# A two-layer pooling and latent-attention decoder: squares, normed chunks and running sums emitted one at a time between attention matmuls; meta tokens through a small tile

## The chip, the cores and the metric

The kernel runs on all 8 NeuronCores of one Trainium2 chip. Each core computes two of the 16 sequences and shares nothing with the others. The metric is the device time of the slowest core, in microseconds (us). A core has five instruction queues that run beside each other, each strictly in its own order: TensorE (PE, with its weight loads shown apart as PEld), VectorE (DVE), ScalarE (ACT), GpSimd (POOL) and SyncE (SP). Here POOL and SP do hardly more than issue DMA transfers: POOL those of the weights (fp32 in memory, cast to bf16 on the way), SP the others.

## The reference

```python
N_META, D_MODEL, SEQ, DEPTH, POOL_WINDOWS = 16, 1024, 2048, 2, (2, 4, 8, 16)
def hybrid_layer(h, ...):
    hn = rmsnorm(h, g_mix)
    u, c_q, c_kv, k_rope, gate_a, gate_b = jnp.split(hn @ w_in, IN_OFFSETS, axis=-1)
    a = pool_mixer(u, pool_w, pool_scale)          # trailing-window means of u, minus u, then 4 small matmuls
    q = (rmsnorm(c_q, q_norm_g) @ w_uq)            # 16 heads, 64 plain + 32 rotary columns
    kv = (rmsnorm(c_kv, kv_norm_g) @ w_ukv)        # 16 heads, 64 key + 64 value columns
    b = mla_attention(...)                         # causal, with one rotary key for all heads
    merged = sigmoid(gate_a) * (a @ w_pa) + sigmoid(gate_b) * (b @ w_pb)
    h = h + merged @ w_o
    hn = rmsnorm(h, g_ffn)
    return h + (silu(hn @ w_gate) * (hn @ w_up)) @ w_down
def reference(x, meta_tokens, ...):
    h = concatenate([meta_tokens for each sequence, x])     # 16 meta tokens come first
    for i in range(DEPTH): h = hybrid_layer(h, ...)
    return rmsnorm(h, final_norm_g)[:, N_META:]
```

## The kernel before

Activations lie transposed: features on the 128 partitions, tokens along the free dimension. The 2064 tokens of a sequence are six blocks of 344 (`BLK`), a block has eight chunks of 128 features (`KC`), and two blocks make a span, the unit of the token-wise work. A core has 12 spans (2 sequences, 2 layers, 3 each). The tile `h` holds two blocks of the fp32 stream, `nx` two blocks of squares or normed values in bf16, `zb` the latents, `U` (a part of the tile `sb_act`) the pooling input of a span, `hn` and `bx` what the token work reads.

**How the order is made.** The Python program emits every instruction into the queue of its engine, with the semaphore waits that follow from the buffers (`Buf`) it reads and writes. `weave` takes two lists of units (a cost and a function) and merges them by the share of their cost already emitted; a unit `("gap", x)` holds the second list back until x ns of the first list's cost have passed. Beside them is a queue `bg` of small pieces. After each unit with a cost above 0, `bgrun(1 + len(bg) // 12)` takes one or more pieces from it; `flush()` takes all.

**The stages.** (1) `first_latents(0)` alone: for each block of sequence 0 the RMS norm, then four groups of eight matmuls (`z_unit`) and two small norms. (2) `attention(0, 0)`, the attention of sequence 0 in layer 0, woven with `first_latents(1)`, the same for sequence 1, and with the start of span 0 (`pre`). (3) to (5) the three other attentions, each woven with the token work of three spans (`tokens`). (6) the token work of the last three spans, alone.

**The norm of a block** in `first_latents` is `sums(i)`: eight Squares on ACT from `h` into `nx`, then `norm_fin`, which emits eight matmuls with a matrix of ones (`ps<-sb_nx,sb_ones`), Ln and Exp on ACT (`sb_rstd`), and returns eight DVE operations `scalar_tensor_tensor` (`sb_nx<-sb_h,sb_smalls,sb_rstd`), which `sums` emits in a row; then the store to `nS` and the load of block i + 2. `sums(i + 1)` is emitted before the z units of block i. The copies `sb_zb<-ps` take the z units out of PSUM on DVE.

**The attention** walks over (head, query block, key tile). A step emits the value matmuls of the tile three back, the score matmul, and one Exp on ACT (`sb_pt<-ps`). The projections of the next head stand between the steps: the query part leaves PSUM on DVE in two operations (`sb_qh<-ps`, L378 and L354), key and value parts on DVE in attention (0, 0) and on ACT in the others. Projections and all token work share three PSUM banks in turn (`dps`); scores have three others, values two.

**The turn** between two spans (`turn_units`): two norms through `bg` (18 pieces, of which two store and load), eight `u_units` groups of matmuls whose results ACT copies into `U`, and for each of the four pooling groups `pool(g)`, five DVE operations (four where no count correction is due): a scan over 688 tokens, a copy of the last sum, the difference into `yT`, a copy of the halo (`sb_halo`). Then four `a_units`, which multiply `yT` by `poolw` and leave PSUM on DVE (`sb_act<-ps,sb_smalls`, L364). `Buf`s of `U` are cells of 344 columns, while a group has 704, so neighbouring groups share a cell: an ACT copy into group g + 1 waits for whatever was emitted before it on group g.

Meta tokens: `load_h` of block 0 writes the first 16 columns of `h` by a DMA from `metaT` [1024, 16], runs of 64 bytes, beside the DMA of `x`.

## Time and profile before

| | us |
|---|---|
| median of 3 runs (lowest, highest) | 5045.38 (4922.98, 5624.58) |
| the profiled execution | 4920.01 |
| its span on the slowest core (of 4894.5 to 4918.5) | 4918.5 |
| busy in it: PE, DVE, ACT, POOL | 4444.1, 2175.1, 2294.5, 206.2 |
| the chain that ended last: PE, DVE, ACT, issue, DMA | 80%, 8%, 5%, 4%, 2% |
| mean granted TensorE clock, of full speed | 0.968 to 0.972 on the eight cores |

The profile is of one execution, on the slowest core. Busy time of PE is modelled, and matmuls overlap, so 90% is not 90% of its peak. The chain is followed back from the last instruction, at each step to what released it; its shares say which engine's work the end hangs on. A row of the timeline gives the start, the duration, the engine, the line, the operation with its output and input, how many were merged, and in brackets how long the engine was idle before it and what ended that. The line is that of a helper, so tiles tell operations apart.

### The profile page before, as it was taken

How to read it: one execution, taken by the hardware profiler on the slowest of the kernel's cores; microseconds unless marked ns; L12 is line 12 of the kernel's file. 1: busy time of each engine (PE TensorE's matmuls, PEld its weight loads, DVE VectorE, ACT ScalarE, POOL GpSimd, SP SyncE). 2: the span in 40 equal slices, each digit the busy share in tenths (PEclk: the TensorE clock that was granted, in tenths of full speed). 3: DMA queues.
4: the chain of work that ended last, by engine and by line, in shares of the span. 5: the costliest groups of instructions: out<-in, count | busy, mean ns of one | idle time of the engine just before them, and what ended most of it. 6: DMA issues, size and time to landing. Idle time of an engine off the chain costs nothing.

```text
span 4918.5 us, 108453 instructions; the slowest of 8 cores (4894.5 to 4918.5 us)
## 1 busy us (share of the span) xinstructions
PE 4444.1 (90%) x38386; PEld 2927.7 (60%) x38888; DVE 2175.1 (44%) x4543; ACT 2294.5 (47%) x4989; POOL 206.2 (4%) x392
## 2 busy tenths in 40 slices
PE   3677899999989979999999989899999998989998
PEld 1344556656656646656656656566666665656565
DVE  3655644254354344444444434434435434434343
ACT  3567755454455455455455445444545543122221
POOL 0000000000000000000000000000000000000000
PEclk8899999999999999999999999999999999999999
DMA  5210254655554554554554464455455456576655
GB/s 133 69 48 25 57 97 94 102 125 100 97 127 90 97 126 96 102 130 93 106 133 88 93 135 87 96 97 127 88 98 122 82 108 142 111 146 116 149 105 103
DMA packets 157562, 508.66 MB, mean 103 GB/s; under 512 B 20592, under 2 KB 98544, under 8 KB 131312
## 3 DMA queue, kind: packets, MB, share of 16 engines
q0 software_dynamic: 56640, 348.51, 40.0%
q1 hardware_dynamic: 98320, 153.05, 9.6%
q8 instruction: 328, 5.37, 0.5%
q14 instruction: 194, 1.59, 0.1%
q10 hardware_dynamic: 2080, 0.13, 0.0%
HBM read 782.64 MB, written 67.50 MB: 173 GB/s over the span
## 4 chain that ended last, share of the span: by engine, by line
PE 80%; DVE 8%; ACT 5%; issue 4%; DMA 2%; DVEq 0%; ACTq 0%; POOL 0%; SPq 0%; POOLq 0%
PE ps L343 80%; ACT sb_pt L351 2%; DMA sb_wb<-wst 1%; DVE sb_nx L357 1%; DVE sb_zb L361 1%; DVE sb_h L357 1%; ACT L351 1%; ACT sb_nx L351 1%; ACT sb_sg L351 1%; DMA sb_h<-metaT 1%; DVE sb_qh L378 1%; ACT sb_rstd L351 1%; DVE sb_qh L354 1%; DVE sb_hn L357 0%; DVE sb_act L357 0%
## 5 line engine op out<-in xcount | busy, mean ns | idle before, releaser
L343 PE MATMUL ps<-sb_hn,sb_wb 128*128 128x344 bf16 x12288 | 2015.0, 313 | 111.9 <-DVE sb_sg L357 28.2
L351 ACT ACTIVATE sb_pt<-ps 128x512 bf16<-128x512 f32 (+4 forms) x2624 | 1299.4, 530 | 881.8 <-PE ps L343 869.9
L343 PEld LDWEIGHTS ps<-sb_hn,sb_wb 128*128 128x128 bf16 x12288 | 1185.3, 99 | 730.8 <-issue 137.6
L343 PE MATMUL ps<-sb_act,sb_wb 128*128 128x344 bf16 x6528 | 1030.3, 309 | 18.2 <-DVE sb_h L357 12.1
L343 PEld LDWEIGHTS ps<-sb_act,sb_wb 128*128 128x128 bf16 x6528 | 628.4, 98 | 338.4 <-issue 25.8
L343 PEld LDWEIGHTS ps<-sb_vh,sb_pt 128*128 128x128 bf16 x9792 | 584.5, 98 | 372.5 <-issue 180.9
L343 PE MATMUL ps<-sb_vh,sb_pt 128*128 128x65 bf16 x9792 | 733.3, 194 | 74.9 <-ACT sb_pt L351 58.6
L343 PE MATMUL ps<-sb_qh,sb_kh 128*128 128x16 bf16 (+4 forms) x3261 | 780.1, 289 | 1.1 <-issue 1.1
L357 DVE SCALAR_TENSOR_TENSOR sb_sg<-sb_sg,ps 128x344 f32<-128x344 f32 x528 | 270.7, 513 | 725.3 <-ACT sb_sg L351 678.0
L351 ACT ACTIVATE sb_sg<-ps 128x344 f32<-128x344 f32 x576 | 263.4, 457 | 604.0 <-PE ps L343 593.9
L357 DVE SCALAR_TENSOR_TENSOR sb_h<-ps,sb_h 128x344 f32<-128x344 f32 x384 | 197.4, 515 | 666.3 <-PE ps L343 665.5
L357 DVE SCALAR_TENSOR_TENSOR sb_eab<-sb_eab,ps 128x344 f32<-128x344 f32 x384 | 196.5, 512 | 461.9 <-PE ps L343 231.3
L384 POOL DMA_DIRECT2D sb_wb<-wst x368 | 195.1, 530 | 3806.7 <-PE ps L343 3805.5
L351 ACT ACTIVATE sb_eab<-ps 128x344 f32<-128x344 f32 x384 | 175.0, 457 | 355.2 <-PE ps L343 211.4
L354 DVE TENSOR_TENSOR sb_act<-sb_sg,ps 128x344 bf16<-128x344 f32 x528 | 269.9, 511 | 157.5 <-PE ps L343 137.3
L351 ACT ACTIVATE sb_nx<-sb_h 128x344 bf16<-128x344 f32 x480 | 225.6, 488 | 217.5 <-DVE sb_h L357 212.7
L343 PEld LDWEIGHTS ps<-sb_qh,sb_kh 128*128 128x128 bf16 x3648 | 283.3, 97 | 18.6 <-issue 0.8
L343 PE MATMUL ps<-sb_bx,sb_wb 128*128 128x344 bf16 x1536 | 255.0, 309 | 4.0 <-DMA sb_bx<-bS 2.3
L343 PE MATMUL ps<-sb_tri,sb_ident 128*128 128x128 bf16 (+1 forms) x1088 | 238.1, 219 | 4.6 <-issue 0.2
L378 DVE CAST sb_qh<-ps 64x512 bf16<-64x512 f32 (+1 forms) x320 | 183.9, 575 | 98.7 <-PE ps L343 97.0
L354 DVE TENSOR_TENSOR sb_qh<-ps,sb_rope 64x512 bf16<-64x512 f32 (+1 forms) x320 | 189.1, 591 | 34.1 <-DVE sb_qh L378 0.9
L343 PEld LDWEIGHTS ps<-sb_bx,sb_wb 128*128 128x128 bf16 x1536 | 147.8, 98 | 79.5 <-issue 6.6
(64 smaller groups left out, 2524.8 us busy)
## 6 DMA issues: line engine op xcount, KB each, us to landing
sb_wb<-wst POOLq DMA_DIRECT2D x176, 1024.0 KB, 8.9
sb_wb<-wst POOLq DMA_DIRECT2D x96, 896.0 KB, 8.0
sb_wb<-wst POOLq DMA_DIRECT2D x96, 704.0 KB, 7.1
sb_h<-xT SPq DMA_DIRECT2D x20, 1376.0 KB, 9.4
nS<-sb_nx SPq DMA_DIRECT2D x24, 688.0 KB, 3.7
sb_hn<-nS SPq DMA_DIRECT2D x24, 688.0 KB, 4.7
sb_bx<-bS SPq DMA_DIRECT2D x24, 688.0 KB, 9.2
hS<-sb_h SPq DMA_DIRECT2D x12, 1376.0 KB, 10.3
```

The lines of the kernel that those rows point to most:

```text
L343: return P.op("pe", lambda e: e.matmul(out, lhsT, rhs, start=start, stop=stop), reads, writes, inc)
L351: return P.op("act", lambda e: e.activation(out=out, in_=in_, func=func, **kw), reads, writes)
L354: return P.op("dve", lambda e: e.tensor_tensor(out=out, in0=in0, in1=in1, op=op), reads, writes)
L357: return P.op("dve", lambda e: e.scalar_tensor_tensor(out=out, in0=in0, scalar=scalar, in1=in1, op0=op0, op1=op1), reads, writes)
L361: return P.op("dve", lambda e: e.tensor_tensor_scan(out, in0, in1, initial, op0, op1), reads, writes)
L378: return P.op("dve", lambda e: e.tensor_copy(out=out, in_=in_), reads, writes)
L384: return P.dma(eng, lambda e: e.dma_start(out=out, in_=in_), sem, reads, writes, beside)
```

## The change

Four things are edited.

1. `first_latents`: the eight Squares of a block are units of cost 0 with a gap of 450 ns behind each. In block i, those of block i + 1 are spread over the z units; `sums(i + 1)` stands behind them, and its eight DVE operations, the store and the load go through `bg`. A gap of 2500 ns and a flush stand ahead of each block's z units, and the final gap of 8000 ns is gone. In stage 1, which is emitted without `weave`, `bg` is flushed ahead of each unit with a cost (the added lines in the loop at the end run after it).
2. `pool(g)`: the scan is one piece in `bg`, the operations behind it another.
3. The list `pre` has a flush between `u_units` and `a_units`.
4. Meta tokens: one DMA at the start brings them, as [128, 128] with runs of 512 bytes, into the new tile `meta`. Where block 0 is loaded, a DVE copy `sb_h<-sb_meta` takes the place of the DMA: four times, at the start, ahead of `first_latents(1)`, in `pre`, and in the turn from span 2 to span 3.

```diff
--- before.py
+++ after.py
@@ -214,7 +214,7 @@
     nc = bass.Bass("TRN2", target_bir_lowering=False)
     dram = lambda n, s, d, k: nc.dram_tensor(n, s, d, kind=k).ap()
     xT = dram("xT", [NS, D, SEQ], F32, "ExternalInput")
-    metaT = dram("metaT", [D, NM], F32, "ExternalInput")
+    metaT = dram("metaT", [128, KC * NM], F32, "ExternalInput")
     wst = dram("wst", [DEPTH * NT_LAYER, 128, TW], F32, "ExternalInput")
     smalls_d = dram("smalls", [128, DEPTH * SM_N], F32, "ExternalInput")
     poolw_d = dram("poolw", [DEPTH, 4, 128, 128], F32, "ExternalInput")
@@ -238,6 +238,7 @@
         ones = sbt("ones", [128, 128], BF16)
         tri = sbt("tri", [128, 256], BF16)
         ident = sbt("ident", [128, 128], BF16)
+        meta = sbt("meta", [128, KC * NM], F32)
         smalls = sbt("smalls", [128, DEPTH * SM_N], F32)
         invc = sbt("invc", [128, 64], F32)
         poolw_t = sbt("poolw", [128, DEPTH * 4 * 128], BF16)
@@ -314,14 +315,13 @@
         zbB, sqqB = ring("zb", 4), ring("sqq", 3)
         rqB, rkB = sgB
         wsumB = [zbB[0:2], zbB[2:4]]
-        cst = {k: Buf(k) for k in ["rope", "smalls", "invc", "tri", "ident", "ones", "poolw0", "poolw1"]}
+        cst = {k: Buf(k) for k in ["meta", "rope", "smalls", "invc", "tri", "ident", "ones", "poolw0", "poolw1"]}
         hSB = [[Buf("hS%d_%d" % (s, i)) for i in range(NB)] for s in range(NS)]
         nSB = [[Buf("nS%d_%d" % (s, i)) for i in range(NB)] for s in range(NS * DEPTH)]
         bSB = [[[Buf("bS%d_%d_%d" % (s, c, q)) for c in range(KC)] for q in range(len(QB))] for s in range(NS * DEPTH)]
 
         wsem = [P.new_dma_sem() for _ in range(3)]
         wasem = [P.new_dma_sem() for _ in range(2)]
-        msem = P.new_dma_sem()
         hsem = [P.new_dma_sem() for _ in range(2)]
         hssem = [P.new_dma_sem() for _ in range(2)]
         nsem = [P.new_dma_sem() for _ in range(2)]
@@ -417,6 +417,8 @@
 
         def flush():
             bgrun(len(bg))
+
+        DMA("sp", meta[:], metaT, P.new_dma_sem(), (), [cst["meta"]])
 
         def constants():
             for k, t, d_ in [("smalls", smalls, smalls_d), ("rope", rope, rope_d), ("invc", invc, invc_d)]:
@@ -656,7 +658,7 @@
                 xs = xT[s].rearrange("(c p) t -> p c t", p=128)
                 pre = P._collect((), hB[b])
                 if i == 0:
-                    DMA("act" if s == 0 else "sp", h[:, b, :, 0:NM], metaT.rearrange("(c p) t -> p c t", p=128), msem, (), hB[b])
+                    CPY(h[:, b, :, 0:NM], meta[:, :].rearrange("p (c t) -> p c t", c=KC), [cst["meta"]], hB[b])
                 DMA("sp", h[:, b, :, lo - i * BLK:], xs[:, :, lo - NM:hi - NM], hsem[b], (), hB[b], pre if i == 0 else None)
             else:
                 DMA("sp", h_t[:, b * KC * BLK:(b + 1) * KC * BLK], hS[s, i], hsem[b], [hSB[s][i]], hB[b])
@@ -729,24 +731,33 @@
 
             def sums(i):
                 b = i % 2
+                bg.extend(norm_fin(b, 0, SM_GMIX, nx, nxB))
+
+                def after():
+                    store_hn(s, 0, i)
+                    if i + 2 < NB:
+                        load_h(s, 0, i + 2)
+
+                bg.append(after)
+
+            def squares(i):
+                out = []
                 for m in range(KC):
-                    square(b, m)
-                for f in norm_fin(b, 0, SM_GMIX, nx, nxB):
-                    f()
-                store_hn(s, 0, i)
-                if i + 2 < NB:
-                    load_h(s, 0, i + 2)
-
+                    out += [(0.0, lambda m=m: square(i % 2, m)), ("gap", 450.0)]
+                return out + [(mm_ns(KC, BLK), lambda: sums(i))]
+
+            units += squares(0)
             tails = []
-            units.append((mm_ns(KC, BLK), lambda: sums(0)))
             for i in range(NB):
-                if i + 1 < NB:
-                    units.append((mm_ns(KC, BLK), lambda i=i: sums(i + 1)))
-                else:
-                    units.append(("gap", 8000.0))
+                sq = squares(i + 1) if i + 1 < NB else []
+                units += [("gap", 2500.0), (0.0, flush)]
                 u, t = lat_units(s, 0, i, wl, "dve")
-                units += u[:1] + tails + u[1:]
+                u = u[:1] + tails + u[1:]
                 tails = t
+                n = len(u)
+                for j, x in enumerate(u):
+                    units.append(x)
+                    units += sq[len(sq) * j // n:len(sq) * (j + 1) // n]
             return units + [("gap", 1500.0)] + tails
 
 
@@ -789,15 +800,19 @@
                 r = g % 2
                 full = ucells(g, 0, UW)
                 ycell = [cell2(24, g, 0), cell2(24, g, 1)]
-                SCAN(wsum[r][:], U[:, g, 16:UW], U[:, g, 16 - wnd:UW - wnd], wsl[:, g:g + 1], ALU.add, ALU.subtract,
-                     full + [wslB], wsumB[r])
-                CPY(wsl[:, g:g + 1], wsum[r][:, SPAN - 1:SPAN], wsumB[r], [wslB])
-                if sp == 0:
-                    TT(wsum[r][:, 0:16], wsum[r][:, 0:16], invc[:, g * 16:(g + 1) * 16], ALU.mult,
-                       wsumB[r] + [cst["invc"]], wsumB[r])
-                STT(yT[:, g, :], wsum[r][:], 1.0 / wnd, U[:, g, 16:UW], ALU.mult, ALU.subtract,
-                    wsumB[r] + full, ycell)
-                CPY(halo3[:, g, :], U[:, g, UW - 16:UW], full, [haloB])
+                bg.append(lambda: SCAN(wsum[r][:], U[:, g, 16:UW], U[:, g, 16 - wnd:UW - wnd], wsl[:, g:g + 1], ALU.add,
+                                       ALU.subtract, full + [wslB], wsumB[r]))
+
+                def rest():
+                    CPY(wsl[:, g:g + 1], wsum[r][:, SPAN - 1:SPAN], wsumB[r], [wslB])
+                    if sp == 0:
+                        TT(wsum[r][:, 0:16], wsum[r][:, 0:16], invc[:, g * 16:(g + 1) * 16], ALU.mult,
+                           wsumB[r] + [cst["invc"]], wsumB[r])
+                    STT(yT[:, g, :], wsum[r][:], 1.0 / wnd, U[:, g, 16:UW], ALU.mult, ALU.subtract,
+                        wsumB[r] + full, ycell)
+                    CPY(halo3[:, g, :], U[:, g, UW - 16:UW], full, [haloB])
+
+                bg.append(rest)
 
             out.append((0.0, start))
             for g in range(4):
@@ -1023,7 +1038,9 @@
                 f()
             if i == 0:
                 constants()
-        pre = [(0.0, lambda: (load_span(load_hn, 0), load_span(load_h, 0)))] + u_units(0) + a_units(0)
+            if c != "gap" and c:
+                flush()
+        pre = [(0.0, lambda: (load_span(load_hn, 0), load_span(load_h, 0)))] + u_units(0) + [(0.0, flush)] + a_units(0)
         weave(attention(0, 0, "dve"), first_latents(1) + pre, bg, bgrun)
         weave(attention(1, 0, "act"), tokens(0), bg, bgrun, 1.03)
         weave(attention(0, 1, "act"), tokens(1), bg, bgrun, 1.03)
@@ -1113,7 +1130,7 @@
         smalls[:, o + SM_KVG:o + SM_KVG + 1] = col(kv_norm_g[l])
         smalls[:, o + SM_GFIN:o + SM_GFIN + 8] = col(final_norm_g)
     rope, tri, invc = _consts()
-    metaT = np.ascontiguousarray(f(meta_tokens).T)
+    metaT = np.ascontiguousarray(f(meta_tokens).T.reshape(KC, 128, NM).transpose(1, 0, 2)).reshape(128, KC * NM)
     poolw = f(pool_w)
     in_maps = []
     for c in range(NCORES):
```

How the order changes, at three places. On **DVE** in stage 1 (from the eighth row of the queue on; `sb_nx<-sb_h` are the normed chunks, `sb_cqn` and `sb_ckvn` the small norms, `sb_eab` and `sb_kr` the rotary key), before:

```order
L357 SCALAR_TENSOR_TENSOR sb_nx<-sb_h,sb_smalls,sb_rstd 128x344 x16
L378 COPY sb_zb<-ps 128x344 x3
L357 SCALAR_TENSOR_TENSOR sb_cqn<-sb_zb,sb_smalls,sb_sg 128x344 x2
L378 COPY sb_zb<-ps 64x344
L357 SCALAR_TENSOR_TENSOR sb_nx<-sb_h,sb_smalls,sb_rstd 128x344 x8
L378 COPY sb_zb<-ps 128x344
```

and now:

```order
L378 COPY sb_h<-sb_meta 128x8x16
L357 SCALAR_TENSOR_TENSOR sb_nx<-sb_h,sb_smalls,sb_rstd 128x344 x8
L378 COPY sb_zb<-ps 128x344 x3
L357 SCALAR_TENSOR_TENSOR sb_cqn<-sb_zb,sb_smalls,sb_sg 128x344 x2
L378 COPY sb_zb<-ps 64x344
L357 SCALAR_TENSOR_TENSOR sb_nx<-sb_h,sb_smalls,sb_rstd 128x344 x8
```

Before, two blocks were normed ahead of the first block's latents, and the third ahead of the second's; now each block is normed just ahead of its own latents.

On **ACT** in attention (0, 0), third block of sequence 1 (`sb_nx<-sb_h` are Squares, `sb_pt<-ps` the attention's Exps, `sb_rstd` Ln and Exp of the norm), before:

```order
L351 ACTIVATE sb_pt<-ps 128x256
L351 ACTIVATE sb_nx<-sb_h 128x344 x8
L351 ACTIVATE sb_rstd<-ps 128x344
L351 ACTIVATE sb_rstd<-sb_rstd 128x344
L351 ACTIVATE sb_pt<-ps 128x128
L351 ACTIVATE sb_pt<-ps 128x512 x9
```

and now, from a block of the same stage:

```order
L351 ACTIVATE sb_nx<-sb_h 128x344
L351 ACTIVATE sb_pt<-ps 128x512 x2
L351 ACTIVATE sb_sg<-ps 128x344
L351 ACTIVATE sb_sg<-sb_sg 128x344
L351 ACTIVATE sb_pt<-ps 128x512
L351 ACTIVATE sb_nx<-sb_h 128x344
L351 ACTIVATE sb_pt<-ps 128x512 x2
L351 ACTIVATE sb_nx<-sb_h 128x344
```

Eight Squares in a row have become single Squares with one to some fifteen Exps between them.

On **DVE** in the turn from span 2 to span 3 (L361 is the scan; the four rows behind it belong to the same pooling group), before:

```order
L357 SCALAR_TENSOR_TENSOR sb_nx<-sb_h,sb_smalls,sb_rstd 128x344 x8
L378 CAST sb_qh<-ps 64x512
L354 TENSOR_TENSOR sb_qh<-ps,sb_rope 64x512
L361 SCALAR_TENSOR_TENSOR sb_zb<-sb_act,sb_wsl 128x688
L378 COPY sb_wsl<-sb_zb 128x1
L354 TENSOR_TENSOR sb_zb<-sb_zb,sb_invc 128x16
L357 SCALAR_TENSOR_TENSOR sb_act<-sb_zb,sb_act 128x688
L378 COPY sb_halo<-sb_act 128x16
L357 SCALAR_TENSOR_TENSOR sb_nx<-sb_h,sb_smalls,sb_rstd 128x344 x7
L378 CAST sb_qh<-ps 64x16
```

and now:

```order
L357 SCALAR_TENSOR_TENSOR sb_nx<-sb_h,sb_smalls,sb_rstd 128x344 x8
L378 CAST sb_qh<-ps 64x512
L354 TENSOR_TENSOR sb_qh<-ps,sb_rope 64x512
L378 COPY sb_h<-sb_meta 128x8x16
L357 SCALAR_TENSOR_TENSOR sb_nx<-sb_h,sb_smalls,sb_rstd 128x344 x7
L378 CAST sb_qh<-ps 64x16
L354 TENSOR_TENSOR sb_qh<-ps,sb_rope 64x16
L357 SCALAR_TENSOR_TENSOR sb_nx<-sb_h,sb_smalls,sb_rstd 128x344
L361 SCALAR_TENSOR_TENSOR sb_zb<-sb_act,sb_wsl 128x688
L378 COPY sb_wsl<-sb_zb 128x1
```

The first pooling group has gone behind the second norm, and the copy of the meta tokens stands between the two norms. It waits for the store `hS<-sb_h` of the block that it overwrites. The other turns show the first of these moves without the second.

## Rows read from the trace of the kernel before

**Rows 1.** The page, part 1: busy time, share of the span, instructions.

```profile
PE 4444.1 (90%) x38386; PEld 2927.7 (60%) x38888; DVE 2175.1 (44%) x4543; ACT 2294.5 (47%) x4989; POOL 206.2 (4%) x392
```

**Rows 2.** Table by stage: length, busy PE, PEld, DVE, ACT, POOL (instructions), clock, DMA.

```profile
0.00:147.00 147.00, 55.71 (x258) 29.48 (x259) 54.85 (x116) 44.31 (x102) 5.02 (x12) 0.84 0.52 136
147.00:655.00 508.00, 396.13 (x4555) 240.30 (x4636) 298.99 (x646) 349.53 (x771) 4.25 (x8) 0.92 0.19 49
655.00:4918.00 4263.00, 3992.26 (x33580) 2657.94 (x33997) 1821.22 (x3782) 1900.67 (x4117) 196.89 (x372) 0.98 0.54 109
```

**Rows 3.** DMA issues of 0 to 40 us: count, KB, us to landing.

```profile
sb_h<-xT SPq DMA_DIRECT2D x1, 1312.0 KB, 25.6
...
sb_h<-metaT ACTq DMA_DIRECT2D x1, 64.0 KB, 31.3
...
sb_smalls<-smalls SPq DMA_DIRECT2D x1, 31.0 KB, 36.1
```

**Rows 4.** Timeline of stage 1: an issue, the first norm, one whole block, the end.

```profile
2.18 19.54 SPq L384 DMA_DIRECT2D sb_smalls<-smalls  x1
...
40.98 3.99 DVE L357 SCALAR_TENSOR_TENSOR sb_nx<-sb_h,sb_smalls,sb_rstd 128x344 bf16<-128x344 f32 x8 [39.07 <-ACT sb_rstd L351]
...
81.52 3.99 DVE L357 SCALAR_TENSOR_TENSOR sb_nx<-sb_h,sb_smalls,sb_rstd 128x344 bf16<-128x344 f32 x8 [6.63 <-ACT sb_rstd L351]
...
86.08 1.33 PE L343 MATMUL ps<-sb_nx,sb_wb 128*128 128x344 bf16 x8 [3.12 <-DVE sb_zb L378]
...
94.64 3.14 ACT L351 ACTIVATE sb_nx<-sb_h 128x344 bf16<-128x344 f32 x8 [1.12 <-PE ps L343]
...
98.04 2.45 PE L343 MATMUL ps<-sb_nx,sb_ones 128*128 128x344 bf16 x8 [3.50 <-ACT sb_nx L351]
...
101.80 3.99 DVE L357 SCALAR_TENSOR_TENSOR sb_nx<-sb_h,sb_smalls,sb_rstd 128x344 bf16<-128x344 f32 x8 [6.51 <-ACT sb_rstd L351]
...
147.56 3.13 ACT L351 ACTIVATE sb_nx<-sb_h 128x344 bf16<-128x344 f32 x8
```

**Rows 5.** Waits of PE in 147 to 655 us: total us, times, longest us.

```profile
PE ps L343 <- ACT sb_nx L351: 23.7, 6, 4.4
PE ps L343 <- DVE sb_qh L354: 23.3, 20, 5.1
```

**Rows 6.** Timeline around a norm of sequence 1 in attention (0, 0).

```profile
433.62 3.15 ACT L351 ACTIVATE sb_nx<-sb_h 128x344 bf16<-128x344 f32 x8
...
437.01 2.45 PE L343 MATMUL ps<-sb_nx,sb_ones 128*128 128x344 bf16 x8 [3.66 <-ACT sb_nx L351]
...
440.77 3.99 DVE L357 SCALAR_TENSOR_TENSOR sb_nx<-sb_h,sb_smalls,sb_rstd 128x344 bf16<-128x344 f32 x8 [5.28 <-ACT sb_rstd L351]
...
442.66 7.44 ACT L351 ACTIVATE sb_pt<-ps 128x512 bf16<-128x512 f32 x16 [0.42 <-PE ps L343]
```

**Rows 7.** Groups of instructions in 147 to 655 us: the table loads of ACT.

```profile
L351 ACT ACT_TABLE_LOAD x1 | 1.3, 1283 | 2.0 <-PE ps L343 2.0
```

**Rows 8.** Waits of ACT over the whole span, for the halo copy of the pooling.

```profile
ACT sb_act L351 <- DVE sb_halo L378: 91.7, 29, 5.0
```

**Rows 9.** Timeline of the turn from span 1 to span 2.

```profile
1369.70 1.65 DVE L361 TENSOR_TENSOR_SCAN sb_zb<-sb_act,sb_wsl 128x688 f32<-128x688 bf16 x1
...
1372.57 0.46 ACT L351 ACTIVATE sb_act<-ps 128x344 bf16<-128x344 f32 x1 [3.15 <-DVE sb_halo L378]
...
1381.32 2.45 PE L343 MATMUL ps<-sb_hn,sb_wb 128*128 128x344 bf16 x8 [4.91 <-DVE sb_qh L354]
```

**Rows 10.** Timeline of the turn from span 2 to span 3.

```profile
1749.64 0.42 SPq L384 DMA_DIRECT2D hS<-sb_h  x1
...
1758.76 0.38 SPq L384 DMA_DIRECT2D sb_h<-metaT  x1
...
1778.57 2.45 PE L343 MATMUL ps<-sb_nx,sb_wb 128*128 128x344 bf16 x8 [8.91 <-DMA sb_wb<-wst]
```

**Rows 11.** Timeline of the turn from span 10 to span 11, with no attention beside it.

```profile
4644.53 2.38 PE L343 MATMUL ps<-sb_act,sb_poolw 128*128 128x344 bf16 x5 [5.90 <-DVE sb_act L364]
```

## The prediction

> **What bounds the kernel now.** I read the page first. PE is busy 90% of the span and no other engine 50% [rows 1], so time can only be won where PE stands idle or runs at the lower of its two clock levels. The table by stage says where that is [rows 2]. In stage 1 (0 to 147 us) PE works 55.7 of 147 us. In stage 2 (147 to 655 us) it works 396.1 of 508, with a mean granted clock of 0.92. In the 4263 us behind, it is busy 94% at 0.98. Stages 1 and 2 are 13% of the span and hold 203 of the 474 idle us, and edits 1 and 4 act there. The third step is to ask who ends the waits of PE in stage 2: the Squares six times for 23.7 us, and the evacuation of the query projections 20 times for 23.3 us [rows 5]. The timeline shows why. The eight Squares stand in the queue in a row for 3.15 us, and the eight ones-matmuls behind the last of them find a PE that has been idle for 3.66 us and runs at half clock (2.45 us, where eight matmuls of that shape at full clock take 1.33). ACT, done with the Squares at 436.8, stands until they end at 439.5, 2.7 us; then DVE is held for 3.99 us by eight normed chunks in a row [rows 4, 6]. In the turns the question is what holds ACT: 91.7 us in 29 waits it stood at the halo copy of a pooling group [rows 8], with Exps queued behind it.
>
> **Start.** The first Squares wait for the meta tokens, which land after 31.3 us, 5 us behind x (25.6 us); without their 64-byte runs the Squares could begin those 5 us sooner [rows 3]. But the first normed chunk also reads `smalls`, issued at 2.18 us and landed after 36.1, so at 38.3 us, and it started at 40.98 [rows 3, 4]. What stands between is 2.6 us, and that is all I count; `smalls` stays queued behind both loads of x. The Trainium skill, "DMA: Bandwidth & Descriptors", section "Rules for kernel authors", says to coalesce many small transfers, since under 64 KB one pays mostly overhead. By that rule alone this edit would bring the whole 5 us; the row of `smalls` speaks against it, and the difference of 2.4 us changes no chance below.
>
> **Stage 1.** Before, a block takes 20.3 us (81.52 to 101.80), a chain over DVE, PE and ACT: chunks, copies, the small norms, last z unit, Squares 3.14, ones-matmuls 2.45, Ln and Exp, chunks [rows 4]. The new order changes four links. The block's own chunks now come just ahead of its z units, so the first z unit, before done in the shadow, lies on the chain: eight matmuls after idle, 2.45, and a hand-over, together +2.7 us. One Square stands ahead of the small norm's Ln on ACT: +0.5. The Squares leave the chain: -3.1 less 0.3 for a hand-over that stays. The ones-matmuls follow the last z unit nearly without a pause, so I take full clock for them, 1.33 instead of 2.45: -1.1. The sum is 19.6 us a block. Before, block 1 was normed right behind block 0; now block 0 must pass through its z units first. It has no small work of a block before it in the queues, and I take 16 us for it, between 19.6 and a bare 12.8 (chunks 3.99, z units 2.45 and 3 x 1.33, ones-matmuls 1.33, Ln and Exp 1.0). So: first chunk 38.4, second block 54.4, sixth 54.4 + 4 x 19.6 = 132.8. Its last z unit ends 13.1 us (81.52 to the Squares released at 94.64) + 3.2 later, at 149.1, against about 146 before, ahead of the Squares at 147.56 [rows 4]. With a hand-over more I take **+4 us** for stage 1, the start included. Bounds: if all ones-matmuls stay at half clock and each z unit waits too, 1.1 + 0.5 us a block more, +12; with block 0 in 12.8 us, and full clock in the z units on the chain, -4.
>
> **Stage 2.** Of a norm of sequence 1, six times: PE idle for the Squares 23.7 us in all [rows 5]; the ones-matmuls 1.1 us too long, five times, 5.6; and behind the block of chunks, the query waits. Of their 23.3 us I lay 13.8 to the norms (5.1 in the first, about 2 in each of four others). That is 43 us. It is given back in two ways. Squares cost ACT 0.39 us apiece wherever they stand, and where only attention steps are left, ACT sets the pace: 16 Exps in 7.44 us without a gap [rows 6]. That holds for the 15 of a head's 41 tiles that have no projection between them, and in part for the others; I take half of 6 x 3.15, so 9.4 us comes back. And Ln still waits in ACT's queue for ones-matmuls that in turn wait for the last Square; before, ACT stood 2.7 us there, now for the matmuls alone, 1.33, hence about 1 us that PE feels, 6 in all. 43 - 9.4 - 6 = **-28 us**. The chunks keep their 4 us of DVE, one with each unit, so DVE is no faster but lets a query evacuation through after 0.5 us instead of 4. Bounds: -8 if half of the 23.7 and the clock are all that returns, less the 9.4; -50 if nothing is given back and full clock shortens the stretches behind. The flush before the `a_units` finds few pieces and costs nothing; the gaps only hold fill back while attention goes on, and the first `u_units` group stands at the same place of PE's queue to within two rows, so no fill is left for the end.
>
> A rule of the Trainium skill speaks against this edit: "ScalarE: Activation LUTs", section "Table sets: the hidden batching unit", says to batch activations by table set, and single Squares between Exps do the opposite. By it, if Square and Exp lay in different sets, each of 48 Squares would bring two reloads. The trace has one table load of 1.28 us in the whole stage, though Squares, Ln and Exps already alternate there [rows 7]. Priced from that row the rule gives 96 x 1.28 = +123 us; it is the rival of the reloads below.
>
> **The turns.** Nine have attention beside them, two have none. DVE does the same work in nearly the same order, and it is full there. What changes is that group 0 of the pooling (1.65 for the scan, 0.86 for the difference and small copies, 2.9 us) stands behind the second norm, so that the next query evacuation is one group earlier, and that the ACT copy into group 1 is now emitted ahead of the scan of group 0 and waits for nothing. In the turn from span 1 to 2 that removes the wait of 3.15 us, and the 4.91 us of PE behind a query evacuation shrink by at most the 2.9 [rows 9]. The waits at groups 2 and 3 stay, the order shows. I take 2.2 us a turn, 20 in nine; bounds 0 and 4. In the two bare turns PE waits 5.90 us for the `a_units`' evacuation, which stands behind all pooling in both orders [rows 11]; 1 us each for gaps in DVE's queue, 2 in all.
>
> **The copy of the meta tokens** is a new wait on DVE, and only in the turn from span 2 to 3 does it wait long: for the store of `h`, issued at 1749.64, after which SP could issue the next load only at 1758.76 [rows 10]. The copy would be reached at about 1750.5, so DVE would stand for 8.2 us. Queued behind it are seven chunks, the last query piece and the pooling; PE needs that query piece's PSUM bank three groups later. PE has cover of some 4 us, and pays about 4. In turn its weights may land sooner relative to it: PE waited 8.91 us there for `wb` [rows 10]. I take +4, bounds -4 and +8. The three other copies wait for nothing late. Turns together: -20 - 2 + 4 = **-18 us**.
>
> **The sum.** The profiled execution took 4920.0 us (span 4918.5). +4 - 28 - 18 = -42 gives **4878 us**, 0.9% less. The three timed runs have a median of 5045, 2.5% above that execution, and a lowest of 4923; my figure belongs beside the lowest. About 2% is what a measurement of this kernel can tell from no change.
>
> **The rivals.**
> A. *The waits change hands.* What Squares and chunks held up in a block they hold up singly, since ACT (349 of 508 us) and DVE (299) are each full in parts of every head [rows 2]. For: 0.465 us per Exp without a gap [rows 6]. Against: PE idle for all of 23.7 us. Stage 2 gives -8, turns -4, stage 1 +4: 4912.
> B. *More than the waits.* PE no longer falls to half clock in stage 2, and freed ACT queues carry through the turns: stage 2 -50, turns 9 x 4 = -36, stage 1 -4: 4830.
> C. *Slower: the lost lead in stage 1.* The norm no longer runs one block ahead, so a block's chunks, first z unit, small norms and Squares form one chain. If PE stays at half clock on all of it and `sumsq` waits for late Squares, a block takes 21.2 us, stage 1 +12, and with the copy behind the store +8. That decides once stages 2 to 6 return less than 20 us: with rival A's 8 + 4 in place of my gains, +12 + 8 - 8 - 4 = +8, and +18 if they return only 2: 4934.
> D. *Table reloads*, +123: 5043. [Rows 7] leave next to no room.
> E. *The change does not do what it says*: the gaps let no Exp between the Squares. The order shows that they are spread, so only in stage 1, where that costs nothing.
>
> **How the numbers follow.** Forecast, 4850 to 4900: 0.54. A: 0.20. B: 0.12. C: 0.12. D: 0.01. E: 0.01. The range leaves out the outer part of B and most of C: 4835 to 4922. Faster by over 2% means below 4822, half of B: 0.06. Slower by over 2%, above 5018, is D and a little beside: 0.02. Within 2%: 0.92.
>
> **What would show it.** In the profile after: the first chunk at about 38.4 us; six norms some 19 to 20 us apart, stage 1 ending near 151 where it ended at 147; in stage 2, waits of PE for `sb_nx` under 8 us in place of 23.7, ones-matmuls at 1.33 us, a length near 480 us, still one table load; ACT's waits for the halo down by a third from 91.7; and one DVE wait of about 8 us for a DMA near 1710. I am wrong if stage 2 keeps its length although the `sb_nx` waits are gone (A), or if the blocks of stage 1 take over 21 us (C).

## The result, and the profile after

The ratio of the changed kernel's time to that of the kernel before is **0.9952, 95% interval 0.9932 to 0.9971**: faster by half a per cent, well inside the 2%. Three of the six timed runs took 4889.5, 4889.9 and 4910.9 us (the last is the profiled one), against 4916 to 4928 before. In the other three the cores of one die had a lower granted clock all along, so the median of all six, 5133 us, lies outside the predicted range, while the times that the comparison uses lie inside it, and where a profile below is like that (`e1_latents`, `e3_meta`, `e5_lead_back`) I read it on cores 0 to 3 alone. The ratio is a gain of 24 us; the two runs near 4890 and the marks below say 33, and what lies between is the end of the profiled run.

The page, first the busy times and then the granted clock in 40 slices, and the view of the cores [rows 1]:

```profile
PE 4467.1 (91%) x38386; PEld 2934.8 (60%) x38888; DVE 2177.9 (44%) x4547; ACT 2289.3 (47%) x4989; POOL 206.0 (4%) x392
...
PEclk8899999999999999999999999999999999999987
```
```profile
core 2: 4909.4 us, clock 0.967
core 3: 4895.3 us, clock 0.967
...
core 6: 4867.0 us, clock 0.974
...
die 0 (median of its cores): 4891.9 us, clock 0.966
die 1 (median of its cores): 4874.9 us, clock 0.972
```

The slowest core is 2, and it is so by its last 200 us alone. The busy times by stretch, for core 2 and then for core 6, show it:

```profile
4702.00:4909.00 207.00, 187.50 (x1056) 114.85 (x1056) 64.91 (x128) 30.55 (x64) 8.46 (x16) 0.79 0.43 83
```
```profile
4591.00:4867.00 276.00, 248.45 (x1669) 163.82 (x1669) 107.39 (x212) 59.02 (x120) 13.74 (x26) 0.95 0.57 114
```

From the last pooling scan to the end core 2 needed 307 us and core 6 276 us, with the same instructions (the second row covers all of these 276 us, the first the last 207 of the 307). PE was granted 0.79 of full speed over 207 us on core 2, with 91% of them busy. The end of this one execution is therefore no reading of the change. Its die 1 ends 33 us before the median core of the kernel before; the two runs near 4890 us lie some 32 us below the mean of the four of before that took 4916 to 4928.

**Marks.** For "where did it go" I took three kinds of marks from the timeline of all eight cores: the first `sb_kh<-sb_kr` copy (stage 2 starts), the last scan of span 0 (stage 2 ends), and the last `sb_act<-ps,sb_smalls` of a turn. Each number below is a median over the cores, minus the same of the kernel before. Before, stage 2 starts at 148.5 us, its last scan at 627.8, and the median core ends at 4908.0.

| us, this minus before | start of stage 2 | end of stage 2 | turn 2 to 3 | turn 5 to 6 | end |
|---|---|---|---|---|---|
| the change, cores 4 to 7 | +5.8 | -19.5 | 0.0 | -5.8 | -33.0 |
| the change, all cores | +6.3 | -16.8 | -1.2 | -6.0 | -23.2 |
| edit 1 alone | +4.0 | -18.3 | -1.0 | -0.5 | -20.4 |
| edits 2 and 3 alone | -1.1 | -0.2 | -7.3 | -7.4 | -19.6 |
| edit 4 alone | +1.3 | +4.6 | +6.6 | +0.3 | +7.0 |
| the change, turn by DMA | +5.6 | -15.7 | -7.7 | -5.6 | -38.1 |

The two turn columns are the change in length of the 375 us that end with the turn, the others are times since the start. The first row is the one to read. In the profile of the change cores 0 and 1 were granted less than the others in stage 2 too, and needed 464.0 and 461.1 us for it, where the six others took 453.0 to 458.3. The busy times of 155 to 614 us, core 0 and then core 5 (behind the busy times: granted clock, DMA share, GB/s):

```profile
155.00:614.00 459.00, 389.46 (x4322) 230.59 (x4323) 281.18 (x607) 325.82 (x723) 3.73 (x7) 0.86 0.18 47
```
```profile
155.00:614.00 459.00, 380.77 (x4425) 226.97 (x4426) 284.76 (x619) 332.93 (x742) 4.25 (x8) 0.94 0.19 52
```

So the change brings +5.8 in stage 1, -25.3 in stage 2 and -13.5 behind it. At the end the three parts run alone add up, -20.4 - 19.6 + 7.0 = -33.0, but not on the way: by the end of stage 2 the parts make -13.9, the change -19.5, and behind it the parts make -19.1, the change -13.5. The sum at the end is in part luck.

**Stage 1** on core 2: ACT, DVE and PE in the timeline [rows 4], then what ended the idle time of PE before its matmuls on `sb_nx`, up to 155 us.

```profile
25.75 3.14 ACT L351 ACTIVATE sb_nx<-sb_h 128x344 bf16<-128x344 f32 x8
...
37.75 3.99 DVE L357 SCALAR_TENSOR_TENSOR sb_nx<-sb_h,sb_smalls,sb_rstd 128x344 bf16<-128x344 f32 x8 [33.90 <-DMA sb_smalls<-smalls]
54.71 3.99 DVE L357 SCALAR_TENSOR_TENSOR sb_nx<-sb_h,sb_smalls,sb_rstd 128x344 bf16<-128x344 f32 x8 [2.25 <-ACT sb_rstd L351]
```
```profile
112.15 2.45 PE L343 MATMUL ps<-sb_nx,sb_ones 128*128 128x344 bf16 x8 [0.29 <-ACT sb_nx L351]
120.04 2.45 PE L343 MATMUL ps<-sb_nx,sb_wb 128*128 128x344 bf16 x8 [5.44 <-DVE sb_nx L357]
...
132.51 1.33 PE L343 MATMUL ps<-sb_nx,sb_ones 128*128 128x344 bf16 x8 [0.41 <-ACT sb_nx L351]
139.28 2.45 PE L343 MATMUL ps<-sb_nx,sb_wb 128*128 128x344 bf16 x8 [5.44 <-DVE sb_nx L357]
```

`smalls` ends the wait of the first chunk, as the prediction had it, and it does so on all eight cores (at 35.2 to 39.7 us). A block takes 20.4 us from z unit to z unit (99.67, 120.04). PE stands for 5.44 us of each, from the ones-matmuls to the first chunk. Four of the six times the ones-matmuls ran at half clock, three of these 0.29 us behind other matmuls; only the last block, behind those at 132.51 with 1.33, takes 19.2.

**Stage 2** on core 2: the same view of the matmuls on `sb_nx` from 145 us, with the causes of idle time below [rows 5].

```profile
L343 PE MATMUL ps<-sb_nx,sb_ones x48: 306/309/494, 170.4 to 476.5; 128*128 128x344 bf16 x48
...
  DVE sb_nx L357: 4.2, 1
  ACT sb_nx L351: 2.5, 5
```

The 23.7 us behind the Squares are 2.5, and the median ones-matmul takes 309 ns where it took 491. Not all of that is won. The waits of PE for Exps (`sb_pt`) rose from 26.0 us to 32.1 on core 2, but as medians of the eight cores they stayed, 25.1 and 25.2. What came back are waits for DVE, on core 6 over its stage 2 (engine, what was waited for, total us, times, longest):

```profile
PE ps L343 <- DVE sb_vh L378: 6.0, 6, 2.1
...
PE ps L343 <- DVE sb_nx L357: 4.2, 1, 4.2
PE ps L343 <- DVE sb_bp L354: 3.9, 3, 2.6
```

Before, these were 2.7, nothing and 0.4: value projections and attention outputs waiting to be taken out of PSUM, and once the first chunk. As medians of the eight cores PE's waits for Squares fell by 21.0 us, those for query evacuations by 6.2 (22.9 to 16.7), the time in ones-matmuls by 7.1 (22.3 to 15.2), and 10.5 came back on these three. ACT again has one table load in the stage [rows 7].

**The turns**: the waits of ACT from 650 to 4800 us [rows 8], and from the timeline of turn 2 to 3 the DVE and the PE row on which the copy of the meta tokens shows [rows 10].

```profile
ACT sb_act L351 <- DVE sb_halo L378: 39.5, 8, 13.5
...
ACT sb_act L351 <- DVE sb_zb L361: 25.9, 5, 6.0
```

The second row is new: ACT now waits for the scan where it waited for the halo copy. Its waits for the pooling fell from 91.7 us to 65.4, not to 39.5.

```profile
1734.75 0.23 DVE L378 COPY sb_h<-sb_meta 128x128 f32<-128x128 f32 x1 [6.50 <-DMA hS<-sb_h]
```
```profile
1739.02 2.45 PE L343 MATMUL ps<-sb_hn,sb_wb 128*128 128x344 bf16 x8 [7.40 <-DVE sb_qh L354]
```

### The profile page after: what moved, and what is told of

Same layout as the page of the kernel before. It is cut to its first block, busy times and chain, and to the rows that moved or that the text cites. A ratio compares the mean times of both kernels' runs of the same rounds, so it can differ in the third digit from the quotient of the medians.

```text
span 4909.4 us, 108476 instructions; the slowest of 8 cores (4866.2 to 4909.4 us)
## 1 busy us (share of the span) xinstructions
PE 4467.1 (91%) x38386; PEld 2934.8 (60%) x38888; DVE 2177.9 (44%) x4547; ACT 2289.3 (47%) x4989; POOL 206.0 (4%) x392
## 4 chain that ended last, share of the span: by engine, by line
PE 80%; DVE 8%; ACT 5%; issue 4%; DMA 2%; DVEq 0%; ACTq 0%; POOL 0%; SPq 0%; POOLq 0%
PE ps L343 80%; ACT sb_pt L351 2%; DVE sb_nx L357 2%; DMA sb_wb<-wst 1%; DVE sb_zb L361 1%; DVE sb_h L357 1%; ACT L351 1%; ACT sb_sg L351 1%; DMA sb_smalls<-smalls 1%; ACT sb_rstd L351 1%; DVE sb_qh L378 1%; DVE sb_hn L357 1%; DVE sb_qh L354 0%; ACT sb_nx L351 0%; DVE sb_eab L354 0%
## 5 line engine op out<-in xcount | busy, mean ns | idle before, releaser
L343 PE MATMUL ps<-sb_act,sb_wb 128*128 128x344 bf16 x6528 | 1041.1, 311 | 18.1 <-DVE sb_h L357 12.1
```

The costliest lines, as they stand in the source:

```text
L343: return P.op("pe", lambda e: e.matmul(out, lhsT, rhs, start=start, stop=stop), reads, writes, inc)
```

## The experiments

### The parts of the change alone

`e1_latents` is the kernel before with edit 1 alone.

```diff
-                for m in range(KC):
-                    square(b, m)
-                for f in norm_fin(b, 0, SM_GMIX, nx, nxB):
-                    f()
+                bg.extend(norm_fin(b, 0, SM_GMIX, nx, nxB))
...
+                    out += [(0.0, lambda m=m: square(i % 2, m)), ("gap", 450.0)]
```

> The kernel before with edit 1 alone (single Squares, chunks through the queue of pieces, in first_latents). Read as medians over the eight cores, the changed kernel entered attention (0, 0) 6.4 us later than the one before (154.9 against 148.5 us) and had its last scan of span 0 16.8 us earlier (611.0 against 627.8), so stage 2 took 23 us less. Theory (the waits of stage 2 carry the gain and the lost lead in stage 1 takes a part back): this kernel alone shows stage 1 longer by 7 to 9 us (no earlier start) and the last scan of span 0 earlier by 13 to 17 us, and keeps that to the end: 0.9965 to 0.998 of before. Rival (the three edits lift each other, the waits change hands if done alone): last scan of span 0 earlier by less than 8 us, end ratio above 0.9985.

Measured on cores 0 to 3: stage 2 starts 4.0 us later, where 7 to 9 were expected, and is 22.3 us shorter; its end is 18.3 us earlier, more than the 13 to 17 expected. The end is 20.4 us earlier, so nothing is given back in the 4250 us behind. The start of the meta tokens is the old one here, and on these cores the first chunk came 0.8 us earlier than on the median core before. From the first chunk to the start of stage 2 it is 5.8 us more; that is the lost lead.

`e2_pooling` has edits 2 and 3 alone.

```diff
+                bg.append(lambda: SCAN(...))
+                def rest(): ...
+                bg.append(rest)
...
-... u_units(0) + a_units(0)
+... u_units(0) + [(0.0, flush)] + a_units(0)
```

> The kernel before with edits 2 and 3 alone (the pooling as two pieces, a flush ahead of the a_units). Theory: nothing before the turns moves (span 0's last scan within 3 us of before), the waits of ACT for the halo copy fall by a third or more, and the nine turns with attention give 8 to 15 us together, the two bare ones 1 to 5: ratio 0.997 to 0.9985. Rival (DVE is full in the turns, so only the waiter changes): the halo waits of ACT fall, waits of PE for the query evacuation stay, ratio above 0.999.

Ratio 0.9961 (0.9942 to 0.9981), the end of the median core 19.6 us earlier, at the upper end of what was expected for the turns (8 to 15 and 1 to 5), but not in the expected way. The gain is not spread over the turns. It is over 7 us in each of the turns 2 to 3 and 5 to 6, 2.6 in 7 to 8 and 2.9 in 10 to 11; the seven others lie between +3.0 and -1.0 us. (In turn 10 to 11 `e3_meta`, which leaves the pooling alone, also gains 2.7, so that one is not shown to be the pooling's.) In turn 0 to 1 on core 2 ACT's waits for the halo fell from 10.2 to 3.3 us, but a wait of 6.0 us for the scan is new, and PE's waits for `sb_qh` stayed (6.4, now 6.6). There the rival was right: the wait only changed its row. In the bare turn 9 to 10 ACT's waits for the pooling did fall, from 9.8 to 0.8 us, and the turn is as long as before (-0.3).

The two turns that gain most are those in which PE waited for weights before [rows 10]: 4.3 to 5.7 us on the cores 0 to 3 in turn 2 to 3 and 4.3 to 8.0 in turn 5 to 6. With these edits the wait for `wb` is gone from the first, and 0 to 2.8 us in the second. The timeline of core 6 in turn 2 to 3 shows why, before and then with these edits:

```profile
1749.28 0.32 SPq L384 DMA_DIRECT2D nS<-sb_nx  x1
...
1753.91 0.46 ACT L351 ACTIVATE sb_act<-ps 128x344 bf16<-128x344 f32 x1 [4.87 <-DVE sb_halo L378]
...
1754.52 2.45 PE L343 MATMUL ps<-sb_hn,sb_wb 128*128 128x344 bf16 x8 [2.89 <-ACT sb_kh L351]
...
1758.30 0.54 POOL L384 DMA_DIRECT2D sb_wa<-wst  x1 [37.31 <-PE ps L343]
```
```profile
1750.00 0.32 SPq L384 DMA_DIRECT2D nS<-sb_nx  x1
...
1754.80 0.54 POOL L384 DMA_DIRECT2D sb_wa<-wst  x1 [33.08 <-PE ps L343]
...
1763.94 0.38 PE L343 MATMUL ps<-sb_vh,sb_pt 128*128 128x65 bf16 x4 [5.02 <-ACT sb_pt L351]
```

Before, ACT's copy stood 4.87 us for the halo, PE stood 2.89 us for what ACT had queued behind it, and the three weight DMAs, which wait for PE to be done with their buffers, were issued 9.0 us behind the store of the normed block (8.5 to 9.0 on the eight cores). Now the copy no longer waits for DVE, PE does not stand there, and they are issued 4.8 us behind that store on all eight. PE stands 5.0 us for an Exp instead, but behind the issue, so that the matmuls that read the weights come no sooner: 20.4 us behind the store before, their wait left out, and 20.8 to 21.3 now. A stall of PE ahead of the issue delays the load and its reader alike; behind it, it gives the load time. That accounts for 4 us of the wait. In turn 5 to 6 it is the same, 8.7 to 8.8 and now 4.6 us. The waits before were 3.0 to 8.9 us; that the loads took 14 to 20 us from issue to landing, by core, is not explained here.

`e3_meta` has edit 4 alone.

```diff
-                    DMA("act" if s == 0 else "sp", h[:, b, :, 0:NM], metaT..., msem, (), hB[b])
+                    CPY(h[:, b, :, 0:NM], meta[:, :]..., [cst["meta"]], hB[b])
```

> The kernel before with edit 4 alone (meta tokens by one DMA and DVE copies). Theory: the first normed chunk starts at 37.5 to 38.5 us in place of 40.98, stage 1 ends 2.5 us earlier, and the turn from span 2 to 3 costs 4 to 8 us more than before, with one DVE wait of about 8 us there, so that the end is 2 to 5 us later than before: ratio 1.0004 to 1.001. Rival (the wait of DVE is covered, PE waits for weights there anyway): that turn as before, ratio 0.9990 to 0.9998.

Ratio 1.0020 (1.0005 to 1.0035): alone this edit makes the kernel slower, at the end by 7 us where 2 to 5 were expected. It gains nothing at the start (+1.3, where -2.5 was expected), loses 3.3 us in stage 2 and 6.6 in turn 2 to 3. The `wb` waits of the two turns stay here (5.0 to 6.0 and 6.1 to 7.2 us on the same four cores), so it is the pooling edit that removes them. In turn 2 to 3 PE stands 8.1 to 11.8 us for ACT here, since the halo copy stands behind the copy of the meta tokens, and the weights are issued 14.4 to 18.0 us behind the store in place of 8.5 to 9.0. The longer stall stands ahead of the issue, and the wait for the weights stays as it was.

`e4_turn_dma` is the changed kernel, but in the turn from span 2 to 3 the meta tokens come by DMA again.

```diff
-                if i == 0:
+                if i == 0 and turn:
+                    DMA("sp", h[:, b, :, 0:NM], metaT..., msem, (), hB[b])
+                elif i == 0:
                     CPY(h[:, b, :, 0:NM], meta[:, :]...
```

> The changed kernel, but in the turn from span 2 to 3 the meta tokens come by the DMA again (runs of 64 bytes, on SP, from the new layout); the three other copies stay on DVE. Theory (the copy that waits for the store of h costs there): as the changed kernel to the turn from span 1 to 2, then 4 to 8 us less up to the last scan of the turn from span 2 to 3, kept to the end: 0.9985 to 0.999 of the changed kernel. Rival (what costs there is the wait for the weights, which comes anyway, or is given back in the turn from span 3 to 4, where the changed kernel gained 5.9 us): that turn or the next one gives it back, and the end is within 2 us of the changed kernel.

Turn 2 to 3 is 7.7 us shorter than before in place of 1.2, and from there every mark stays 3 to 6 us ahead of the changed kernel's; the end is at -38.1. The copy behind the store costs 6.5 us, as in `e3_meta` (6.6). In that turn the DVE wait for a DMA is gone, and PE now stands for 5.02 us, for an Exp:

```profile
1745.55 0.34 PE L344 MATMUL ps<-sb_vh,sb_pt 128*128 128x65 bf16 x4 [5.02 <-ACT sb_pt L352]
```

### Which half of edit 1

`e7_chunks_row` keeps the Squares spread, and emits the chunks in a row again; `e8_squares_row` does the reverse.

```diff
-                bg.extend(norm_fin(b, 0, SM_GMIX, nx, nxB))
+                for f in norm_fin(b, 0, SM_GMIX, nx, nxB):
+                    f()
```

> The changed kernel with the Squares still spread one by one, but the eight normed chunks emitted in a row again as soon as Ln and Exp are. If the Squares carry the gain of stage 2 (23 us there), 15 to 20 of it stay and only the query waits come back (six blocks x 1 to 1.4 us): stage 2 is 3 to 8 us longer than in the changed kernel. If the chunks on DVE were what held the query evacuations, 10 us or more of the gain are lost, and the waits of PE for the query evacuation rise again from 18 us to over 23.

```diff
-                out = []
-                for m in range(KC):
-                    out += [(0.0, lambda m=m: square(i % 2, m)), ("gap", 450.0)]
-                return out + [(mm_ns(KC, BLK), lambda: sums(i))]
+                def both():
+                    for m in range(KC):
+                        square(i % 2, m)
+                    sums(i)
+                return [(mm_ns(KC, BLK), both)]
```

> The changed kernel with the chunks spread, but the eight Squares of a block in a row again, in one unit with their ones-matmuls, at the end of each block. If the Squares in a row are the cost, stage 2 loses 15 to 20 of its 23 us: six waits of PE of 3 to 4 us each at the ones-matmuls, which run at half clock again (2.45 us). If chunks carry the gain, stage 2 stays within 5 us of the changed kernel. Stage 1 gets longer too, since its Squares now stand on the chain: 6 x 2 to 3 us.

With the chunks in a row stage 2 was 21.7 us shorter than before, against 23.1 in the change on all cores and 25.3 on its cores 4 to 7; ratio 0.9944 (0.9926 to 0.9962). That is 1.4 to 3.6 us, and no more than the scatter: the other kernels whose stage 2 has the order of the change are 21.2 to 24.8 us shorter than before. With the Squares in a row stage 2 was 4.1 us *longer* than before, more than the loss of 15 to 20 that was expected, and it started 10.2 us later. All of the gain, as far as it can be told, is the Squares'. The waits of PE in stage 2, of core 2, chunks in a row first, then Squares in a row, tell why:

```profile
PE ps L343 <- DVE sb_rc L370: 17.8, 10, 3.8
PE ps L343 <- DVE sb_qh L354: 10.0, 14, 1.7
```
```profile
PE ps L343 <- ACT sb_nx L351: 29.8, 6, 10.0
```

Chunks in a row do hold DVE, but what they hold then is the reciprocal behind an attention output (17.8 us, where the change has 8.0), while the query waits even fall (16.8 to 10.0). The sum of the two stays at 25 to 28 us. Squares in a row bring back 19.8 us in five waits, 4.0 each, as before, and a sixth of 10.0.

`e11_no_gap` keeps everything but the gaps of 450 ns, so that pairs of Squares stand together and the first block's eight stand in a row.

```diff
-                    out += [(0.0, lambda m=m: square(i % 2, m)), ("gap", 450.0)]
+                    out += [(0.0, lambda m=m: square(i % 2, m))]
```

> The changed kernel without the gaps of 450 ns behind each Square, so that two Squares stand in a row between z units and the ones-matmuls are merged in about a head's step earlier. If it is enough that the eight Squares are not in one row, stage 2 keeps its length within 4 us of the changed kernel (456 us from the start of attention to the last scan of span 0); if single Squares with an Exp between are needed, it loses 5 to 12 us of its 23.

Stage 2 was only 8.1 us shorter than before, and the end is at -16.3: 15 to 17 of the 23 to 25 us hang on the gaps, more than the 5 to 12 expected. Ten of them are one wait, of the first norm:

```profile
159.76 3.15 ACT L351 ACTIVATE sb_nx<-sb_h 128x344 bf16<-128x344 f32 x8 [5.46 <-DVE sb_h L378]
```
```profile
163.16 2.45 PE L343 MATMUL ps<-sb_nx,sb_ones 128*128 128x344 bf16 x8 [10.00 <-ACT sb_nx L351]
```

The Squares wait there for the copy of the meta tokens, which DVE reaches at 159.38 behind the start of the attention, and PE's ones-matmuls stand right behind them, ahead of the projections. With gaps the same ACT wait of 5.46 us is there and costs less, since the ones-matmuls come at 170.4, after the first projections. The edit that spreads the Squares covers a wait which edit 4 made.

### Stage 1 and the start

`e5_lead_back` is the changed kernel with `first_latents(0)` in the old order.

```diff
+        def first_latents_old(s): ...
...
-        for i, (c, f) in enumerate(first_latents(0)):
+        for i, (c, f) in enumerate(first_latents_old(0)):
```

> The changed kernel, but stage 1 is emitted in the old order (norm of block i+1 ahead of the latents of block i, eight Squares in a row); stage 2, the turns and the meta copies stay as changed. If the lost lead of the norm is what makes stage 1 longer (theory), the attention of stage 2 starts again near 148 to 150 us in place of 154.8, with the six blocks 20.3 us apart and a first block without its own 17 us, and every later mark lies 5 to 6 us earlier than in the changed kernel; the end, at undisturbed clock, near 38 us below the kernel before. Rival: the new start (meta tokens by a copy behind a DMA) costs it, then stage 1 still ends near 154.

Stage 2 started at -0.3 us in place of +6.3 and was 22.1 us shorter than before; cores 0 to 3 ended 36.9 us ahead of the median core before. Ratio 0.9939 (0.9918 to 0.9961).

`e6_smalls_first` issues the small table right behind the meta tokens, ahead of both loads of `x`.

```diff
+        DMA("sp", smalls[:], smalls_d, P.new_dma_sem(), (), [cst["smalls"]])
...
-            for k, t, d_ in [("smalls", smalls, smalls_d), ("rope", rope, rope_d), ("invc", invc, invc_d)]:
+            for k, t, d_ in [("rope", rope, rope_d), ("invc", invc, invc_d)]:
```

> The changed kernel with one edit, the small table issued right behind the meta tokens, ahead of both loads of x. In the changed order of stage 1 the second load of x is not wanted before the z units of block 0, so its delay (37.7 us in the combined kernel where 33.0 without) should stay hidden: first chunk near 33.1 us in place of 37.8, and all of stage 1 4 to 5 us earlier, attention of stage 2 at 150 to 151. Rival: the later load of block 1 or of the weights binds, then attention starts at 153 to 155 as in the changed kernel.

The first chunk started at 35.0 us in place of 37.1 (medians of the eight cores), stage 2 at +4.0 in place of +6.3, and cores 0 to 3 ended 35.1 us ahead of the median core before. Half of the expected 4 to 5 us came, because the first Squares now start at 27.7, where they started at 24.9: the 16 DMA engines are 95% busy in the first 30 us of core 2, and what is put ahead delays what is behind.

### The pieces of the pooling

`e12_pool_one` makes scan and rest one piece.

```diff
-                bg.append(lambda: SCAN(...))
                 def rest():
+                    SCAN(...)
```

> The changed kernel, but the scan and the operations behind it are one piece of the queue of small pieces, not two. PE's order is the same; on DVE some query evacuations and reciprocals stand up to 1.2 us later. If the gain of the turns (12 us) is from the pooling standing behind the second norm, so that its ACT copies wait for nothing, all of it stays within 3 us; if it is from letting an evacuation through between scan and difference, 5 us or more are lost over the turns.

The end of the median core is at -32.3, and from the end of stage 2 it gains 13.9 us, where cores 4 to 7 of the changed kernel gain 13.5. That the scan is a piece of its own is worth nothing that shows; what is left of the edit is that group 0 stands behind the second norm.

### A combination

`e9_combined` puts together the old order of stage 1, the small table first, and the DMA in turn 2 to 3; `e10_lead_turn` leaves the small table where it was.

> Three edits on top of the changed kernel: stage 1 in the old order, the small table issued ahead of the loads of x, and the meta tokens fetched by DMA again in the turn from span 2 to 3 alone. If the terms add, the first chunk starts near 33 us (5 earlier), attention of stage 2 starts near 144 instead of 154.8, and the turn from 2 to 3 keeps 5 us: 15 us less than the changed kernel, an end near 4863 at undisturbed clock, 0.990 to 0.992 of the kernel before. Rival: x lands later behind the small table and the start keeps its length; then 10 us less.

> Two edits on top of the changed kernel: stage 1 in the old order and the meta tokens by DMA again in the turn from span 2 to 3 alone; the small table stays behind the loads of x. If the terms of the two single experiments add, attention of stage 2 starts 0.3 us before its time in the kernel before (148 us), stage 2 is 22 us shorter, the turns bring 12 to 18, and the end lies 40 to 42 us below the kernel before, 0.991 to 0.992 of its time. Rival: the turns give back what stage 1 saves, since their order shifts; then the end stays near the 38 us of the experiment with the turn alone.

`e9_combined` started stage 2 at +2.5 us, not at the expected -4, and ended at -38.9. Its rival was right: with the norm one block ahead, the second load of `x` is wanted at once, and it lands at 37.7 us where `e5_lead_back` had it at 33.0 (starts of the second row of Squares on core 2). `e10_lead_turn` gave 0.9912 (0.9875 to 0.9949), the end at -37.7. The ratio flatters it, since two of the eleven runs of before that it is held against took 4964 us; without these two it is 0.9929. Six of its runs took 4883.1 to 4885.7 us, 4 to 7 us below the changed kernel's better ones. In it stage 2 starts at +2.0, on cores that spread from 144.1 to 154.5 us; `e5_lead_back`, with the same stage 1, had 143.9 to 151.9. So the old order is worth 3.6 to 6.6 us in stage 1, at the mercy of when `x` and `smalls` land, and the DMA in the turn some 5. At the end of the median core the two do not add: -36.9 and -38.1 singly, -37.7 together, where 40 to 42 were expected. Its rival (the end stays near 38) was right, though not shown by its cause: `e10_lead_turn` had its first chunk at 38.1 us and `e5_lead_back` at 36.4, which is 1.7 of the 4 us.

## Why the prediction was right or wrong

The forecast was -42 us, and the marks show -33: stage 1 +5.8 for +4, stage 2 -25.3 for -28, the turns -13.5 for -18. The big mechanism, waits for Squares in a row, was right. What failed are three steps: a gain at the start that was not there, 13.8 us of query waits laid to the chunks, and 4 us of cover that PE did not have behind the copy. The timed ratio is lower still, 24 us, by the last 200 us of one run. None of the rivals came. D is out by one table load; A by stage 2, B by stage 2 and the turns; C is out since a block took 20.4 us and not 21.2, and the later stages brought 39 us and not under 20. (C's 4934 should be 4938, by its own sum.)

- **Start, -2.6.** Measured nothing: the first chunk started at 36.6 us before and at 37.1 after, as medians of the cores. The step that failed is the choice of row: I read the start on the slowest core [rows 3, 4], where it was at 40.98. The other cores had it at 32.8 to 40.1. The reason, that `smalls` binds once the meta tokens do not, was right on all eight cores.
- **Stage 1, +4.** Measured +5.8, or +6.3 on all cores. The miss is the start: from the first chunk to the start of stage 2 the median core took 111.7 us before and 117.7 now, 6.0 more, where the forecast has 4 + 2.6 = 6.6. Inside that sum "I take full clock for them, 1.33 instead of 2.45" was mis-sized: 23 of 40 groups of ones-matmuls behind the first block kept 2.45, a block took 20.4 us for 19.6, block 0 took 17.0 for 16, and the first to the sixth chunk took 96 to 99 us for 94.4. That the sum is near all the same is luck.
- **Stage 2, -28.** Measured -25.3, or -23.1 on all cores. The waits for Squares fell as said, the clock of the ones-matmuls too. The term that failed is the 13.8 us of query waits laid to the chunks: with the chunks in a row and the Squares spread, stage 2 lost 1.4 to 3.6 us. That is a wrong attribution: the query waits fell by 6.2 us in the change and by 13 with the chunks in a row, but then the reciprocals' waits rose by 10. The give-back was wrong as well: I took 9.4 us on ACT's Exps, which took nothing back, and named no wait for DVE, where 10.5 came back. The two errors nearly cancel, so the size of the sum is luck in part.
- **The turns, -22 without the copy.** Measured -22.4 (the change with the DMA in the turn, -38.1 + 15.7). The sum was right and its reasoning was not: "2.2 us a turn, 20 in nine" is some 7 us in two turns, 3 in two others and nothing in the rest. The largest part is the wait for `wb` of the turns 2 to 3 and 5 to 6, which I had named only where I bounded the copy. It goes because PE no longer stands for ACT's copy ahead of the issue of the weights, which comes 4 us sooner. I had the wait of ACT right and followed it to the wrong reader.
- **The copy, +4.** Measured +6.5; DVE waited 6.50 us where I said 8.2, and PE 7.40. "PE has cover of some 4 us" is what failed: it had next to none. That it also costs the first norm of sequence 1 I did not see; I wrote that the three other copies wait for nothing late.
- "The gaps only hold fill back" is wrong. They hold 15 to 17 of the 23 to 25 us of stage 2.

Left open: what the spread chunks are worth beyond the scatter of 4 us between kernels with the same stage 2, and why the weight loads of one turn take 14 us from issue to landing on one core and 20 on another.

## What to carry to other kernels

Short work of a waited-for chain, put in a row on the engine that paces the main loop, costs its whole length and a clock drop each time (23.7 us of waits here, and 7 in matmuls at half clock); spread one by one with a step of the main loop between, 2.5 of it stayed and some 10 came back as waits for the engine next in line. The spreading must be enforced, and the consumer must stand far enough behind the last piece. Test each idle group by changing its supposed cause alone: a wait that ends at an engine held by two kinds of work moves from one reader to another. Waits of an engine that paces nothing count by what stands behind them: 9 us of ACT's waits gone in a bare turn brought nothing, while 4.9 us of them in another held PE for 2.9 us ahead of the issue of the next weights, and without them the issue came 4 us sooner and the turn got over 7 us shorter. When a wait for a DMA is found, ask first when it was issued and by whom it was held. A wait read on one core can be that core's alone: ACT's 6 us here were. A copy that replaces a small DMA inherits the DMA's wait and puts it into an engine's queue; use it where its buffer has long been free. And read a start-up on all cores, since the same loads land up to 8 us apart on the eight cores there.

## What the hardware showed that I had not expected

- In the first 60 us the same loads end at quite different times by core: the first Squares of the kernel before start between 25.6 and 33.8 us. With the meta tokens as one DMA with 512-byte runs they start between 24.2 and 25.9 on all eight. The two parts without that edit still show the spread (25.3 to 31.3 and 26.0 to 31.0), edit 4 alone does not (23.8 to 25.9). No run tells the longer runs from the other queue that issues them.
- Eight matmuls that stand 0.29 us behind a busy stretch can still run at half clock: 2.45 us at 112.15, but 1.33 at 132.51, in blocks that are otherwise alike. PE had done the same work since its last stop in both (from 108.84 and from 129.21 us), so that does not tell the two apart.
- Two neighbouring cores can be granted about 0.8 of full speed while the others are not. Cores 2 and 3 had 0.79 and 0.80 over their last 205 us and lost some 30 us, when cores 0 and 1, as busy, had 0.96 and 0.95 over their last 280 (4600 to 4880 us). Cores 0 and 1 had 0.86 and 0.87 in stage 2, where cores 5 and 6 had 0.94 and 0.95. Another kernel (`e6_smalls_first`) shows the same on the other die: 0.79 in the last 226 us of cores 4 and 5, of which core 4 ended at 4926.5 us.
